# Transposing row tiles 4 to 15 of the first norm by DMA instead of on TensorE

### Which function is being tuned?

```python
u = rms_norm(x, norm_mix_w)              # x is (4, 2048, 2048), norm over the last axis
z = u @ w_in                             # (2048 -> 11264); one 1024 wide part is hi, the values of HGRN2
h = x + mixer_block(u, ...)              # HGRN2 recurrence and band attention, gated, projected
h = h + jnp.square(jax.nn.relu(rms_norm(h, norm_mlp_w) @ w_up)) @ w_down
return rms_norm(h, norm_final_w)
```

### What was edited?

Tiles 0 to 3 go on as before. For tiles 4 to 15 SyncE issues a transposing DMA from `xn` straight into the columns of `uT`, after a wait for the weights of slot c; TensorE's transposes and both PSUM copies of these tiles are gone. TensorE waits for the DMA's semaphore before the tile's matmuls, and VectorE waits for it before it writes that `xn` buffer again. The loads of row tiles 8 to 15 are issued by the same queue, each behind the transpose of the tile four before it.

```diff
+        def wait_transposed(e, i):
+            if i < 4:
+                e.wait_ge(n_ea, i + 1)
+                e.wait_ge(n_ed, i + 1)
+            else:
+                e.wait_ge(n_t[i % 2], 16 * (i // 2 - 1))
...
-            for i in range(1, 16):
-                if i >= 4:
-                    e.wait_ge(n_xn, i - 3)
+            for i in range(1, 4):
                 x_tile(i)
+            for i in range(4, 8):
+                e.wait_ge(n_xn, i - 3)
+                x_tile(i)
+            e.wait_ge(w_in_s[2], 16)
+            for i in range(4, 16):
+                uT, ts = tile_cols(i)
+                e.wait_ge(n_xn, i + 1)
+                e.dma_start_transpose(out=uT[:, :, ts], in_=xn[i % 2]).then_inc(n_t[i % 2], 16)
+                if i + 4 < 16:
+                    x_tile(i + 4)
...
         def pe_values(e, i):
             uT, ts = tile_cols(i)
-            e.wait_ge(n_ea, i + 1)
-            e.wait_ge(n_ed, i + 1)
+            wait_transposed(e, i)
...
             for i in range(16):
-                if i + 1 < 16:
+                if i + 1 < 4:
                     pe_transpose(e, i + 1)
                 pe_values(e, i)
...
             elif m == 1:
-                e.wait_ge(n_ea, 16)
+                e.wait_ge(n_ea, 4)
...
-                e.wait_ge(n_tp, 2 * i + 1)
-                e.activation(out=uT[:, 0:8, ts], in_=bk[6]..., func=AF.Copy).then_inc(n_ea, 1)
+                if i < 4:
+                    e.wait_ge(n_tp, 2 * i + 1)
+                    e.activation(out=uT[:, 0:8, ts], in_=bk[6]..., func=AF.Copy).then_inc(n_ea, 1)
...
-                if i >= 2:
+                if 2 <= i < 6:
                     e.wait_ge(n_tp, 2 * (i - 1))
+                elif i >= 6:
+                    e.wait_ge(n_t[i % 2], 16 * (i // 2 - 2))
                 e.scalar_tensor_tensor(out=xn[i % 2], in0=xts[i % 4], ...).then_inc(n_xn, 1)
...
-                e.wait_ge(n_tp, 2 * i + 2)
-                e.tensor_copy(uT[:, 8:16, ts], bk[7]...).then_inc(n_ed, 1)
+                if i < 4:
+                    e.wait_ge(n_tp, 2 * i + 2)
+                    e.tensor_copy(uT[:, 8:16, ts], bk[7]...).then_inc(n_ed, 1)
```

More of the change, by code:

```diff
@@ L244, in build_nc @@
         hd_g, hd_P, hd_k, hd_s, hd_one = sem("hd_g"), sem("hd_P"), sem("hd_k"), sem("hd_s"), sem("hd_one")
+        n_t = [sem("n_t_%s" % c) for c in "ab"]
         (p_q, p_f, p_g, p_tr, p_u, p_A, p_o, p_ms) = [sem("p_" + c) for c in ("q", "f", "g", "tr", "u", "A", "o", "ms")]
@@ L273, in seg_of, with tile_cols @@
             return [f[:, s * 2048 + k * 128:s * 2048 + (k + 1) * 128] for k in range(16)]
+        def tile_cols(i):
+            uT, t0 = ublk(i // 4)
+            return uT, slice(t0 + (i % 4) * 128, t0 + (i % 4) * 128 + 128)
+        def wait_transposed(e, i):
[4 more added lines that the diff above has]
+                e.wait_ge(n_t[i % 2], 16 * (i // 2 - 1))
         def chain(e, out, lhs, rhs, done):
@@ L443, in pe_transpose @@
                 ins.then_inc(n_tp, 1)
-        def tile_cols(i):
-            uT, t0 = ublk(i // 4)
-            return uT, slice(t0 + (i % 4) * 128, t0 + (i % 4) * 128 + 128)
         def pe_values(e, i):
             uT, ts = tile_cols(i)
-            e.wait_ge(n_ea, i + 1)
-            e.wait_ge(n_ed, i + 1)
+            wait_transposed(e, i)
             for g in range(2):
@@ L872, in act_norm @@
                 uT, ts = tile_cols(i)
-                e.wait_ge(n_tp, 2 * i + 1)
-                e.activation(out=uT[:, 0:8, ts], in_=bk[6].bitcast(BF16).rearrange("p (a b) -> p a b", b=128), func=AF.Copy).then_inc(n_ea, 1)
+                if i < 4:
+                    e.wait_ge(n_tp, 2 * i + 1)
+                    e.activation(out=uT[:, 0:8, ts], in_=bk[6].bitcast(BF16).rearrange("p (a b) -> p a b", b=128), func=AF.Copy).then_inc(n_ea, 1)
                 if i + 2 < 16:
@@ L1106, in dve_norm @@
                 uT, ts = tile_cols(i)
-                e.wait_ge(n_tp, 2 * i + 2)
-                e.tensor_copy(uT[:, 8:16, ts], bk[7].bitcast(BF16).rearrange("p (a b) -> p a b", b=128)).then_inc(n_ed, 1)
+                if i < 4:
+                    e.wait_ge(n_tp, 2 * i + 2)
+                    e.tensor_copy(uT[:, 8:16, ts], bk[7].bitcast(BF16).rearrange("p (a b) -> p a b", b=128)).then_inc(n_ed, 1)
                 if i + 2 < 16:
```

### What does the profiler show before the change?

One profiled execution on the slowest core, in us unless ns is written; L12 is line 12 of the kernel. 1 busy time (PEld: TensorE's weight loads), 2 busy tenths in 40 slices (PEclk: granted clock), 3 DMA queues, 4 the chain that ended last, 5 costly groups with the idle time before them and its releaser, 6 DMA issues.

```text
span 2126.0 us, 29364 instructions; the slowest of 8 cores (2120.4 to 2126.0 us)
## 1 busy us (share of the span) xinstructions
PE 2009.8 (95%) x11400; PEld 984.0 (46%) x11400; DVE 858.0 (40%) x1070; ACT 492.9 (23%) x743; POOL 113.9 (5%) x217
## 2 busy tenths in 40 slices
PE   0899999999999889999999999999999999999994
PEld 0454545565666444444444444444444444444441
DVE  0543555643444421112213434444444444444436
ACT  0542367743443421111102310000000000000013
POOL 1000023320000000000000000000000000000000
PEclk9999999999999899999999999999999999999998
DMA  9524333343221354334372834444444444444303
GB/s 187 182 86 70 60 56 65 70 88 93 41 41 31 61 154 84 75 75 86 74 168 50 151 68 80 80 80 80 80 80 80 80 80 74 71 72 72 70 0 158
DMA packets 16119, 178.06 MB, mean 84 GB/s; under 512 B 2288, under 2 KB 2288, under 8 KB 2288
## 3 DMA queue, kind: packets, MB, share of 16 engines
q0 software_dynamic: 10224, 136.32, 35.5%
q1 hardware_dynamic: 5760, 39.87, 5.3%
HBM read 304.10 MB, written 8.39 MB: 147 GB/s over the span
## 4 chain that ended last, share of the span: by engine, by line
PE 93%; DMA 3%; DVE 2%; issue 1%; ACT 0%; SPq 0%; POOL 0%; DVEq 0%; ACTq 0%; POOLq 0%
PE ps L278 56%; PE ps L838 21%; PE ps L513 8%; PE ps L677 3%; DMA hb<-hbias 2%; PE ps L700 1%; PE ps L717 1%; DVE hres L1296 1%; PE ps L442 1%; DMA rbt_s<-rbt 1%; PE ps L569 0%; PE ps L724 0%; PE ps L583 0%; PE ps L580 0%; PE ps L477 0%
## 5 line engine op out<-in xcount | busy, mean ns | idle before, releaser
L1296 DVE TENSOR_TENSOR hres<-hres,ps 128x2048 f32<-128x2048 f32 x128 | 292.9, 2288 | 260.3 <-PE ps L838 260.3
L278 PE MATMUL ps<-uT_own,wslot_a 128*128 128x512 bf16 x1536 | 348.6, 382 | 2.6 <-DVE uT_own L1332 1.4
L838 PE MATMUL ps<-wslot_b,hid_b 128*128 128x512 bf16 x1024 | 236.0, 384 | 18.3 <-DVE hres L1296 18.3
L278 PEld LDWEIGHTS ps<-uT_own,wslot_a 128*128 128x128 bf16 x1536 | 150.4, 98 | 183.9 <-issue 8.1
L278 PE MATMUL ps<-uT_own,wslot_d 128*128 128x512 bf16 x1024 | 231.5, 379 | 0.0
L838 PE MATMUL ps<-wslot_c,hid_a 128*128 128x512 bf16 x1024 | 231.5, 379 | 0.0
L838 PEld LDWEIGHTS ps<-wslot_b,hid_b 128*128 128x128 bf16 x1024 | 100.8, 99 | 144.2 <-issue 27.6
L838 PEld LDWEIGHTS ps<-wslot_c,hid_a 128*128 128x128 bf16 x1024 | 100.2, 98 | 120.8
L278 PEld LDWEIGHTS ps<-uT_own,wslot_d 128*128 128x128 bf16 x1024 | 100.2, 98 | 120.8
L1053 ACT ACTIVATE rr_a<-ps 128x512 f32<-128x512 f32 x64 | 38.3, 598 | 393.7 <-PE ps L278 393.7
L278 PE MATMUL ps<-uT_own,wslot_c 128*128 128x512 bf16 x576 | 128.6, 379 | 0.0
(11 more groups left out here) (296 smaller groups left out, 2204.9 us busy)
## 6 DMA issues: line engine op xcount, KB each, us to landing
wslot_a<-w_up POOLq DMA_DIRECT2D x8, 2048.0 KB, 24.0
wslot_c<-w_down POOLq DMA_DIRECT2D x8, 2048.0 KB, 16.3
wslot_d<-w_up POOLq DMA_DIRECT2D x8, 2048.0 KB, 24.3
wslot_b<-w_down POOLq DMA_DIRECT2D x8, 2048.0 KB, 16.2
wslot_a<-w_gate POOLq DMA_DIRECT2D x6, 1536.0 KB, 11.3
hres<-xw SPq DMA_DIRECT2D x8, 1024.0 KB, 13.8
wslot_b<-w_gate POOLq DMA_DIRECT2D x5, 1536.0 KB, 11.4
wslot_c<-w_gate POOLq DMA_DIRECT2D x5, 1536.0 KB, 11.2
```

The source lines that it names most:

```text
L278: ins = e.matmul(out, lhsT=lhs[i], rhs=rhs[i], start=i == 0, stop=i == len(lhs) - 1)
L838: ins = e.matmul(bk[4 + cg], lhsT=hid[fb % 2][:, k, t * 128:(t + 1) * 128], rhs=sb[:, k, cg * 512:(cg + 1) * 512], start=k == 0, stop=k == 3)
L1296: e.tensor_tensor(out=hres[:, t, :], in0=hres[:, t, :], in1=ps[:, 2048:4096], op=ALU.add).then_inc(y_d, 1)
```

### How fast was the old version?

| | |
|---|---|
| time of the profiled execution | 2127.6 us |
| its span, slowest core (core 3) | 2126.0 us |
| TensorE matmul busy | 2009.8 us (95% of the span) |
| VectorE, ScalarE, GpSimd busy | 858.0, 492.9, 113.9 us |
| granted TensorE clock of the core, mean | 0.989 |
| chain that ended last | TensorE 93%, DMA 3%, VectorE 2%, issue 1% |

### What happened to the run time?

The kernel needs nearly the same time, 0.45% less.

The changed kernel takes 2118.84 us (median), the kernel before 2128.38 us: 9.5 us less. The ratio of the times is 0.9955, with a 95% interval of 0.9940 to 0.9969. The profiled execution takes 2118.42 us, its slowest core spans 2116.6 us (2126.0 us before).

The account below looks back on a forecast made before the run. The prediction took TensorE to bound the first norm, at 7.80 us a tile. Taking 12 x 0.89 = 10.7 us of transposes off gave 2129.2 - 10.7 = 2118.5 us, with a range of 2116.5 to 2138 us.

Parts of the forecast that it names:

- TensorE sets the pace, and 12 x 0.89 = 10.7 us come off: First norm, 88.61 to 189.13 us: only TensorE is on the chain; dropping transposes of tiles 4 to 15 saves 10.7 us.
- The PSUM copies were off the path: First norm: the PSUM copies removed with the transposes were off the chain of waits.
- The DMA takes 5 to 10 us and stays inside the slack: Between a tile's scaling and its matmuls: the added transposing DMA takes an estimated 5 to 10 us, without TensorE waiting.
- The slack, from the end of a tile's scaling to its matmuls, is 10.5 us: First norm: two tiles of matmuls, 13.8 us, less 3.3 us leave about 10.5 us for the DMA.
- The wait for the weights of slot c costs nothing: Before the DMA transposes: this wait is free, since the weights land within 47 us of their issue at the start.
- Everything later simply moves forward: After the first norm: later weight loads start when TensorE has used up a slot, so the rest should move forward.
- The way to slower: 16 us a transpose, 9.4 us a tile, 2145 us: First norm: 16 us transposes make two tiles take 18.9 us, ending some 16 us later; slower had chance 0.25.
- the two-buffer formula: First norm: each `xn` buffer is rewritten only after its transpose, so two tiles take 16 + 2.35 + 0.5 = 18.9 us.

### Why was the prediction right, and where its steps were off?

The main cause of the measured outcome: twelve groups of block transposes, 0.89 us each, are gone from TensorE's queue in a stretch where TensorE is never idle. The tile period falls from 7.80 to 6.91 us, and the first norm is 10.7 us shorter (118.8 against 129.4 us, means of eight cores). With the DMA transposes kept and as many useless transposes put back on TensorE, the kernel took 2127.91 us, the same as before the change (2127.92 us, measured beside it). The changed kernel took 2118.84 us, the kernel before 2128.38 us.

- **TensorE sets the pace, and 12 x 0.89 = 10.7 us come off.** Right for the norm, and proportional there: with only the last six tiles transposed by DMA the norm was 5.2 us shorter (the whole kernel 3.3 us).
- **The PSUM copies were off the path.** Right: with the useless transposes on TensorE the copies stayed away, and nothing was gained.
- **The DMA takes 5 to 10 us and stays inside the slack.** Right in the outcome: it lands in 4.3 to 8.4 us, and TensorE never waits for it. The price was a guess from a plain load, and the prediction counted neither the queue (held 1.8 to 5.1 us by each transpose) nor the DMA engines, whose share rose from 0.41 to 1.01 (80 to 130 us). That both still kept up with a tile every 6.91 us was luck.
- **The slack, from the end of a tile's scaling to its matmuls, is 10.5 us.** Mis-sized: it is 17.2 us (tile 6: scaled at 90.77 us, matmuls from 107.93 us). The prediction took the scaling of a tile to follow the value copies of three tiles back; in VectorE's program order it follows those of four tiles back, one tile of 6.91 us earlier. The error was on the safe side.
- **The wait for the weights of slot c costs nothing.** Right: these weights land 48.1 us after their issue at the start, and the first transpose is issued at 78.50 us, in order behind the scaling of its tile.
- **Everything later simply moves forward.** Nearly. In the profiled executions the norm's last value copy starts 10.4 us earlier (mean of the cores) and the spans end 8.0 us earlier; over more runs (14 before, 4 after) the spans are 9.1 us shorter on the mean, and the medians of the time differ by 9.5 us. The predicted 2118.5 us stands against 2118.84 us (2119.31 us over all six runs). That it came so near is in part luck: the gain was 9.5 us and not 10.7 us, but the prediction subtracted from 2129.18 us, the median of three runs, and six runs give 2128.38 us. The loss that the profiled pair shows sits at the start of the attention: the load of the bias table, which TensorE waits for, took 12.6 us and not 11.2 us (mean of the cores), and the granted clock around it was lower (0.85 to 0.95 over 35 us, against 0.95 to 1.00 before). With six tiles changed it took 12.1 us; with the useless transposes put back, 11.3 us. Why this load got longer was not settled; the change doesn't touch it. The two cores of a pair began it 0.6 us apart on the mean in the changed kernel and 1.7 us before (each counted from its own span's start), which would fit two loads in each other's way, but with three transposing DMAs a tile they began 2.0 us apart and it still took 12.1 us.
- **The way to slower: 16 us a transpose, 9.4 us a tile, 2145 us.** The time of a kernel with three transposing DMAs for each of eight tiles, 2146.77 us, lies close to it, but by another mechanism. The prediction let the transposes of two tiles overlap, bound only by the two buffers. In that run each landed in about 4.9 us, and the queue handed them out one after the other, so a tile took 11.3 to 12.7 us. The step that would have failed is the two-buffer formula; the resource to count was the time of the queue and of the DMA engines behind it. Both were busy throughout (mean engine share 1.07 from 80 to 170 us), and which of them is the limit was not separated.

### What carries over to other kernels?

When an engine is busy without a gap, work of known length taken off its queue shortens that stretch by just that length, if what replaces it fits into the distance between producer and consumer; read this distance from the program order of every engine on the way. Count the issuing queue's time and the DMA engines' share as well as a DMA's latency: a transposing DMA plus a load took up to 5.09 + 1.31 = 6.4 us of the queue in a period of 6.91 us here, and the engines showed no free time (share 1.01 from 80 to 130 us), so there was almost nothing left for a time. A gain early in a kernel can be partly spent again where a later stage waits for a load.

### What did the runs show of the hardware that was not expected?

- A transposing DMA holds its queue far longer than a plain one: 1.8 to 5.1 us against 0.33 us for a row tile's load of twice the bytes. The three longest (3.79, 4.86 and 5.09 us) are the three where a row tile's load had been issued less than 3 us before. The plain loads behind transposes also took longer to issue (0.58 to 1.31 us). Whether the queue itself or the busy DMA engines cause this was not separated.
- It moves small pieces: the changed kernel has 27248 - 2288 = 24960 more packets under 512 B for 46.16 - 39.87 = 6.29 MB, that is 2080 packets and 524 KB a transpose. At 4.3 us, the shortest landing, this is 122 GB/s. Its bytes move in a part of that time: of the transpose issued at 152.99 us the first moved some 1.2 us later, and then mostly 205 to 221 GB/s for about 2.5 us. The Trainium skill, "DMA: Bandwidth & Descriptors", section "Latency and other measured facts", gives 261 GB/s for a transposing DMA in one kernel; counted from issue to landing, this case shows less than half of that, and while the bytes move about four fifths.
- The loads of row tiles 8 to 15, beside the transposes, land in 6.0 to 7.9 us (medians by buffer), against 4.8 to 4.9 us for the same eight loads before.
- TensorE's clock fell after TensorE had to wait: with three transposes a tile the granted clock was 0.92 of the full 2.4 GHz on the mean from 80 to 170 us (1.00 in the changed kernel), and 16 matmuls behind a wait of 4.2 us took 5.30 us and not 3.62 us, some of them at the lower level of 1.2 GHz (granted clock 0.50 from 139 to 141 us).
- In the profiled executions of all five kernels, of the cores 0 and 1, 2 and 3, 4 and 5, 6 and 7, the one that began the bias table's load first, counted from its own span's start, had the shorter time to landing, in all 20 pairs (in the changed kernel 11.8 us against 13.5 us on the mean).
